# Delta-rule keys left unnormalised, with norms from the Gram diagonal as factors per token, in a hybrid attention / DeltaNet / expert block

## Time and profile before

| | before |
|---|---|
| timed runs | 691.04 us (688.41 to 697.57) |
| profiled execution, slowest core | 691.5 us |
| spans of the 8 cores | 671.6 to 691.5 us |
| PE busy | 493.8 us, 71% |
| DVE busy | 335.3 us, 48% |
| ACT busy | 166.2 us, 24% |
| POOL busy | 253.4 us, 37% |
| granted TensorE clock, dies 0 and 1 | 0.856, 0.856 |
| PE busy, 130 to 197 us (core of pair 1) | 62.39 of 67.00 us, clock 0.95 |
| PE busy, 330 to 440 us | 97.44 of 110.00 us, clock 0.98 |
| PE busy, 440 to 691 us | 117.53 of 251.00 us, DMA share 0.88 |

### The profile page before, as it was taken

The page is one execution under the profiler, slowest core; times in us unless marked ns, Lnnn a source line. Parts: engine busy times, 40 slices in busy tenths (PEclk is TensorE's granted clock), DMA queues, the critical chain, the costliest instruction groups (busy, mean ns, idle before and its releaser), DMA issues. The chain is left out here.

```text
span 691.5 us, 10347 instructions; the slowest of 8 cores (671.6 to 691.5 us)
## 1 busy us (share of the span) xinstructions
PE 493.8 (71%) x4080; PEld 314.1 (45%) x4080; DVE 335.3 (48%) x805; ACT 166.2 (24%) x306; POOL 253.4 (37%) x231
## 2 busy tenths in 40 slices
PE   3796299998998999898699988873362235333555
PEld 1374178576886678666576754542110001000111
DVE  3863834455355555554133421258667284333432
ACT  3444421146223441542542211120102010000000
POOL 1423905113511250131114000037577647777620
PEclk9897689999898999999999999997587657655568
DMA  8616160714310250119200219859799979999992
GB/s 247 212 66 195 39 241 36 243 62 154 122 33 31 74 202 3 62 42 349 98 2 13 110 45 361 292 212 319 284 298 364 329 238 276 322 314 320 326 329 107
DMA packets 30847, 127.42 MB, mean 184 GB/s; under 512 B 4408, under 2 KB 5176, under 8 KB 27088
## 3 DMA queue, kind: packets, MB, share of 16 engines
q0 software_dynamic: 18432, 67.12, 29.7%
q1 hardware_dynamic: 12368, 59.65, 25.1%
HBM read 126.47 MB, written 0.28 MB: 183 GB/s over the span
## 5 line engine op out<-in xcount | busy, mean ns | idle before, releaser
L97 POOL TENSOR_TENSOR w_lo<-late,w_hi 128x1024 fp32r<-128x1024 f32 x24 | 57.0, 2379 | 163.2 <-ACT w_hi L91 163.2
L1566 PE MATMUL ps<-out_w,pf_spread 128*64 128x512 f32 x160 | 55.7, 833 | 70.5 <-DVE pf_spread L1752 40.5
L1741 DVE SCALAR_TENSOR_TENSOR pf_product<-query_w,pf_h_rows 128x1024 f32<-128x1024 f32 x57 | 68.4, 1223 | 60.1 <-DMA query_w<-in_down,pf_index 44.2
L1493 POOL DMA_INDIRECT query_w<-in_down,pf_index x57 | 62.8, 1102 | 85.2 <-DVE pf_rest L1709 48.3
L53 PE MATMUL ps<-h_lo,w_hi 128*128 128x512 f32 x160 | 77.5, 484 | 22.6 <-ACT mb_x L505 8.8
L54 PE MATMUL ps<-h_hi,w_lo 128*128 128x512 f32 x160 | 66.4, 415 | 0.0
L55 PE MATMUL ps<-h_hi,w_hi 128*128 128x512 f32 x160 | 66.3, 414 | 0.0
L1566 PEld LDWEIGHTS ps<-out_w,pf_spread 128*64 128x64 f32 x160 | 12.8, 179 | 112.7 <-DVE pf_spread L1752 45.3
L1566 PE MATMUL ps<-pf_up_rest,pf_spread 128*64 128x512 f32 x96 | 33.0, 819 | 37.1 <-DVE pf_spread L1752 25.3
L1498 POOL DMA_INDIRECT out_w<-in_up,pf_index x40 | 46.3, 1157 | 12.3 <-issue 12.0
L53 PEld LDWEIGHTS ps<-h_lo,w_hi 128*128 128x128 f32 x160 | 32.4, 202 | 40.5 <-issue 22.3
(11 more groups left out here) (269 smaller groups left out, 934.4 us busy)
## 6 DMA issues: line engine op xcount, KB each, us to landing
late<-in_w_small SPq DMA_DIRECT2D x18, 1024.0 KB, 5.5
late<-in_w_kv SPq DMA_DIRECT2D x24, 512.0 KB, 9.2
late<-in_w_proj SPq DMA_DIRECT2D x3, 2048.0 KB, 9.2
out_w<-in_w_out SPq DMA_DIRECT2D x2, 2048.0 KB, 13.0
query_w<-in_w_query SPq DMA_DIRECT2D x2, 2048.0 KB, 23.1
late<-in_w_query SPq DMA_DIRECT2D x2, 2048.0 KB, 14.5
mb_x<-in_xT SPq DMA_DIRECT2D x4, 512.0 KB, 6.7
late<-rows_dram SPq DMA_DIRECT2D x8, 256.0 KB, 9.2
```

Source lines behind the costliest of these rows:

```text
L97: pool.tensor_tensor(self.part(self.lo, m), self.part(self.raw, m), self.part(self.hi, m).bitcast(F32), ALU.subtract).then_inc(self.lo_mad ...
L1493: pool.indirect_dma_start(down_slot(n), None, down_dram, rows(n)).then_inc(down_in[n % DOWN_RING], 16)
L1566: ins = pe.matmul(ps[halves[half], bank, part], x, weights[:, columns[half]][:, part], start=first, stop=last)
L1741: dve.scalar_tensor_tensor(out=product[:, n % 2, :], in0=down_slot(n), scalar=1.0, in1=h_rows[:], op0=ALU.mult, op1=ALU.mult, accum_out=do ...
```

```diff
@@ -164,7 +164,8 @@
         x_in = sb("x", [P, KD, TOK])
         squares = sb("squares", [P, KD, TOK])
         raw_k, y_k, var_k, raw_v = (x_in[:, 2 * n:2 * n + 2, :] for n in range(4))
-        vT, kT = squares[:, 0:2, :], squares[:, 2:4, :]
+        vT = squares[:, 0:2, :]
+        keys_of = (y_k, squares[:, 2:4, :])
         gain = sb("gain", [P, KD])
         qT = sb("qT", [P, 2, OWN])
         qdT = sb("qdT", [P, 2, 2, OWN])
@@ -190,6 +191,10 @@
         egl = own_rows[:, 2 * HEADS * OWN:].rearrange("p (h c) -> p h c", c=NT)
         gate_n = sb("gate_n", [P, PAIRS, HD])
         norm_row = sb("norm_row", [P, HD])
+        key_sum = sb("key_sum", [P, 2, NT])
+        key_inv = sb("key_inv", [P, 2, NT])
+        key_ln = sb("key_ln", [P, 2, NT])
+        key_norm = sb("key_norm", [P, 2, NT])
         o_raw = sb("o_raw", [P, HD])
         osq = sb("osq", [P, HD])
         o1 = sb("o1", [P, HD])
@@ -260,7 +265,7 @@
         gate_made = sem("gate_made")
         both = lambda names: [f"{n}_{x}" for n in names for x in X]
         CHUNKS = list(range(NT - 1, -1, -1))
-        pe_front = Steps(sem("pe_front"), ["k0", "q0", "k1", "q1", "v0", "sums_k0", "sums_k1", "sums_q", "v1", "m0", "m1"])
+        pe_front = Steps(sem("pe_front"), ["k0", "q0", "k1", "q1", "v0", "sums_q", "v1", "m0", "m1"])
         pe_core = Steps(sem("pe_core"),
                         both(["turn_k"]) + both(["gram"]) + both(["T0"]) + both(["turn_v"])
                         + both([f"{s}{l}" for l in range(1, LEVELS + 1) for s in ("AxT", "TxP")])
@@ -300,8 +305,9 @@
         small = Stream(ctx, nc, "mbs", [w_small[n] for n in range(len(tiles))], 2,
                        late[:, 1].rearrange("p (s k) (b c) -> p s (k b) c", s=2, c=P), freed)
         act_front = Steps(sem("act_front"), ["raw_k0", "raw_q0", "raw_k1", "raw_q1", "silu_k0", "silu_q0", "silu_k1",
-                                             "square_k0", "square_k1", "silu_q1", "square_q", "ln_k0", "raw_v0", "ln_k1",
-                                             "ln_q", "root_k", "root_q", "raw_v1", "decay", "silu_v0", "silu_v1", "merged"])
+                                             "silu_q1", "raw_v0", "square_q", "ln_q", "root_q", "decay", "raw_v1", "silu_v0",
+                                             "silu_v1", "merged"])
+        act_keys = Steps(sem("act_keys"), ["ln", "norm"])
         act_core = Steps(sem("act_core"), both(["k_tok", "v_tok"]))
         act_decay = Steps(sem("act_decay"), ["rate", "e", "ln", "inv", "egc", "egl", "bcol", "ecols"])
         act_k = Steps(sem("act_k"), ["k", "sq", "ln", "root"])
@@ -311,12 +317,10 @@
         act_asked = Steps(sem("act_asked"), ["q", "sq", "ln", "root", "turned"])
         act_tail = Steps(sem("act_tail"), ["raw", "square_o", "ln_o", "root_o"])
         TAPS = [(t, x, s) for t, x in (("k", 0), ("q", 0), ("k", 1), ("q", 1), ("v", 0), ("v", 1)) for s in range(1, CONV)]
-        KEYS_AT = len(TAPS) - (CONV - 1)
-        dve_front = Steps(sem("dve_front"), [f"{t}{x}_tap{s}" for t, x, s in TAPS[:KEYS_AT]] + ["k0", "k1"]
-                          + [f"{t}{x}_tap{s}" for t, x, s in TAPS[KEYS_AT:]])
+        dve_front = Steps(sem("dve_front"), [f"{t}{x}_tap{s}" for t, x, s in TAPS])
         pool_front = Steps(sem("pool_front"), ["diff0", "diff1", "own0", "own1", "masked0", "masked1", "q0", "q1", "qd0", "qd1"])
         dve_core = Steps(sem("dve_core"),
-                         [f"{n}_{x}" for x in X for n in ("A", "attn")] + both(["A0", "TT0", "T0"])
+                         both(["sum"]) + ["inv"] + [f"{n}_{x}" for x in X for n in ("A", "attn")] + both(["A0", "TT0", "T0"])
                          + [n for l in range(1, LEVELS) for n in both([f"P{l}"])
                             + [f"{s}{l}_{x}" for x in X for s in ("T", "TT")]]
                          + both([f"P{LEVELS}", f"T{LEVELS}"])
@@ -522,43 +526,35 @@
 
             def front(f):
                 for x in X:
-                    evacuate("k", x, f, F0, TOK, 0, raw_k[:, x], y_k[:, x])
+                    evacuate("k", x, f, F0, TOK, 0, raw_k[:, x], keys_of[f % 2][:, x])
                     if f or x:
                         split(f, x)
                     evacuate("q", x, f, F1, BACK + OWN, BACK, raw_q[:, x], y_q[:, x])
                     if f == 0:
                         (decays, decay_exps)[x]()
-                silu("k", 0, f, y_k[:, 0])
+                silu("k", 0, f, keys_of[f % 2][:, 0])
                 silu("q", 0, f, y_q[:, 0])
-                silu("k", 1, f, y_k[:, 1])
-                for x in X:
-                    own(f"silu_k{x}", f)
-                    act.activation(raw_k[:, x], y_k[:, x], ACT.Square).then_inc(act_front.sem, 1)
+                silu("k", 1, f, keys_of[f % 2][:, 1])
                 silu("q", 1, f, y_q[:, 1])
                 if f == GATES_F:
                     act.wait_ge(gate_used, 4)
                     act.activation(gate_n[:].rearrange("p j e -> p (j e)"), ps[:, F1, :], ACT.Silu).then_inc(gate_silu, 1)
+                evacuate("v", 0, f, F0, TOK, 0, raw_v[:, 0], vT[:, 0])
                 own("silu_q1", f)
                 act.activation(sq_q[:], y_q[:], ACT.Square).then_inc(act_front.sem, 1)
                 ln_and_exp()
-                for x in X:
-                    act.wait_ge(pe_front.sem, pe_front.after(f"sums_k{x}", f))
-                    act.activation(var_k[:, x], ps[:, F1, :], ACT.Ln, bias=biases[:, 0:1]).then_inc(act_front.sem, 1)
-                    if x == 0:
-                        evacuate("v", 0, f, F0, TOK, 0, raw_v[:, 0], vT[:, 0])
-                        split(f, 2)
+                split(f, 2)
                 act.wait_ge(pe_front.sem, pe_front.after("sums_q", f))
                 act.activation(var_q[:].rearrange("p x t -> p (x t)"), ps[:, F1, 0:2 * OWN], ACT.Ln,
                                bias=biases[:, 0:1]).then_inc(act_front.sem, 1)
                 own("ln_q", f)
-                act.activation(var_k[:], var_k[:], ACT.Exp, scale=-0.5).then_inc(act_front.sem, 1)
                 act.activation(var_q[:], var_q[:], ACT.Exp, bias=biases[:, 1:2], scale=-0.5).then_inc(act_front.sem, 1)
                 if f == 0:
                     column_exps()
-                evacuate("v", 1, f, F0, TOK, 0, raw_v[:, 1], vT[:, 1])
                 act.wait_ge(pool_front.sem, pool_front.after("masked1", f))
                 act.activation(decay[:], decay[:], ACT.Exp)
                 act.activation(decay_q[:], decay_q[:], ACT.Exp).then_inc(act_front.sem, 1)
+                evacuate("v", 1, f, F0, TOK, 0, raw_v[:, 1], vT[:, 1])
                 split(f, 3)
                 for x in X:
                     silu("v", x, f, vT[:, x])
@@ -665,6 +661,12 @@
                 for j in range(PAIRS):
                     outputs(j)
 
+            def key_norms(p):
+                act.wait_ge(dve_core.sem, dve_core.after("sum_1", p))
+                act.activation(key_ln[:], key_sum[:], ACT.Ln).then_inc(act_keys.sem, 1)
+                act.wait_ge(act_keys.sem, act_keys.after("ln", p))
+                act.activation(key_norm[:], key_ln[:], ACT.Exp, scale=0.5).then_inc(act_keys.sem, 1)
+
             def raw_outputs(p):
                 act.wait_ge(pe_core.sem, pe_core.after("out", p))
                 act.copy(o_raw[:], ps[:, LOWER[1], OUT]).then_inc(act_tail.sem, 1)
@@ -675,7 +677,7 @@
                 act.wait_ge(act_tail.sem, act_tail.after("ln_o", p))
                 act.activation(ovar[:], ovar[:], ACT.Exp, scale=-0.5).then_inc(act_tail.sem, 1)
 
-            for steps in (act_front, act_core, act_decay, act_band, act_root, act_exp, act_pT, act_v, act_o, act_asked, act_tail):
+            for steps in (act_front, act_core, act_keys, act_decay, act_band, act_root, act_exp, act_pT, act_v, act_o, act_asked, act_tail):
                 steps.open(act)
             w.hi_made.open(act)
             ln_and_exp()
@@ -695,8 +697,10 @@
             act.activation(rate[:], consts["a_log"][:], ACT.Exp).then_inc(act_decay.sem, 1)
             w.high(act, 0, (1,))
             front(0)
+            ln_and_exp()
             for p in range(PAIRS):
                 token_major(p)
+                key_norms(p)
                 if p + 1 < PAIRS:
                     front(p + 1)
                 else:
@@ -755,12 +759,12 @@
 
             class Front(Fill):
                 FIRST = ["k0"] * KD + ["q0", "k1", "q0"] + ["k1"] * 3 + ["q1"] + ["k1"] * 4 + ["q1"]
-                REST = (["v0"] * KD + ["sums_k0"] + ["v1"] * 2 + ["sums_k1"] + ["v1"] * 3 + ["sums_q"] + ["v1"] * 3
+                REST = (["v0"] * KD + ["v1"] * 5 + ["sums_q"] + ["v1"] * 3
                         + ["m0"] * 2 + ["m1"] * 2)
                 FREED = {"k0": ("raw_v1", -1), "q0": ("merged", -1), "k1": ("raw_k0", 0), "q1": ("raw_q0", 0), "v0": ("raw_k1", 0),
-                         "sums_k0": ("raw_q1", 0), "v1": ("raw_v0", 0), "sums_k1": ("ln_k0", 0), "sums_q": ("ln_k1", 0),
+                         "v1": ("raw_v0", 0), "sums_q": ("raw_q1", 0),
```

(61 more changed lines are left out.)

## The result

The changed kernel takes 688.05 us (median of 20 runs, 683.69 to 692.19) against 692.69 us for the kernel before, timed beside it. The ratio is 0.995, 95% interval 0.9927 to 0.9972: faster by some 3.5 us by the ratio (the medians differ by 4.6), less than half of the 8 us forecast. Some executions of every kernel are longer by over 1.5%, or with a lower granted clock on one half of the chip, and the ratios and mean spans leave these out. The mean span of the eight cores is 676.2 us (17 runs) against 681.2 us before, that of the slowest core 685.7 against 689.4 us. The two figures for the kernel before come from 12 runs timed later, beside most of the experiments; seven runs of it on another chip gave 680.0 and 692.5 us, so these differences are rougher than the ratio.

The account below looks back on a forecast made before the run. TensorE, nearly always busy until about 425 us, was taken to bound the kernel: shortening its row of work shortens the kernel. Terms 11 + 7 + 2 - 9 - 3 = 8 us gained; predicted 682.5 us, range 674 to 690.

Parts of the forecast that it names:

- First pair: First pair's front: without the held key product, the triangle mask starts near 85.3 instead of 96.20, about 11 us gained.
- The key sums on TensorE: Later pairs: the eight column sums over keys held TensorE 10.3 us; removing the six beyond the first front gains some 7.
- The new chain: VectorE after the last Gram product: 7.2 us instead of 3.3, so TensorE waits about 3 in three pairs, 9 lost.
- The second value projection behind the first: Value projections: the second, now directly behind the first, waits for its bank to be emptied, 3 us lost.
- The pair's end: End of each pair: no key product there any more, 2 us gained.
- Passing through to the end: Mixer to expert stage: the 8 us sum reaches the kernel's end, since the expert stage starts when the mixer is done.
- the later pairs: Pairs after the first: 7 us gained from key sums and 2 at the pair's end, against 9 and 3 lost.

## Why the gain was real but less than half of the forecast

The main cause of the measured outcome: in the first pair VectorE had been held about 13 to 15 us, on six of the eight cores, behind an unbroken run of GpSimd instructions, and removing the key product, the instruction that was held, did not remove the hold. It passed to the next instruction with two operands in SBUF, a convolution tap (13.07 us instead of 0.75), which the program puts ahead of the new sums. So the start of the triangle's first step on TensorE (T0) came 3.0 us earlier on the mean of the cores (98.3 to 95.3 us), not 11. With those taps moved behind the sums and products T0 came at 91.0 and the kernel took 679.82 us, ratio to before 0.9877 (0.9777 to 0.9977); with GpSimd's 4.6 us mask addition left out T0 came at 90.0 and the kernel took 679.83 us, ratio 0.9808 (0.9721 to 0.9895). The changed kernel as it is has 0.995 (0.9927 to 0.9972). The second main error is the work taken off TensorE, the column sums over keys: 7 us of gain were counted for it, and putting it back cost some 2 us of the mixer and nothing in the kernel's time.

Point by point:

1. First pair, forecast 11 us: this step failed. Its reading of the held product was right, and so was that the triangle's mask, also with two SBUF operands, could be held. It overlooked the three taps of the second value half, which VectorE reaches in order before the sums. The kernel before shows them on core 0, directly behind the held product:

```profile
85.78 2.31 DVE L1187 SCALAR_TENSOR_TENSOR mb_squares<-mb_x,c_conv,mb_squares 128x511 f32<-128x511 f32 x3
```

   With these taps moved behind the products, T0 started 3.8 us after the end of GpSimd's run on every core; before it was 13.1 to 14.2 on the six held cores. So nearly 10 of the 11 us were to be had on a held core, but with the taps ahead, where T0 starts 8.3 to 8.4 us after the run's end, only about 5 were. The step also took core 0 for all: on the other two cores of the kernel before the key product ran in 0.7 us an instruction, just ahead of GpSimd's run, and T0 started 1.9 us after the run's end. There the change lost 6.5 us, counted in this way, as T0 now starts 8.3 us after it as on the rest (T0 at 93.9 and 93.0 before, 96.3 and 96.6 after). Which cores escape depends on the execution: with the mask addition left out of the kernel before, it was cores 2 and 5.

2. Which instructions are held: with the taps out of the way, sums and products that read PSUM and one SBUF tile kept 0.29 us through GpSimd's 2.35 and 4.60 us instructions, while taps with both operands in SBUF waited. The Trainium skill, "SBUF — State Buffer", section "SBUF: two separate sides" with its part "Who interferes with whom", says that a VectorE instruction with two SBUF inputs contends for a shared port pair with a GpSimd instruction that reads SBUF, that whichever starts first keeps the pair for its whole instruction while the other fully blocks, and that a VectorE instruction with at most one SBUF input, outside the 2-port modes, does not contend. The traces agree on which instructions are held and which are not, but the measured hold can be longer than one GpSimd instruction: one tap stayed in flight until the last of several in a row ended (86.59 and 86.64 us).

3. The key sums on TensorE, forecast 7 us: failed in size. They held TensorE 1.82 us for each pair, 5.5 for the three, and put back alone they moved the mixer's end by 0.9 us, at equal granted clock by some 2. The forecast read a busy share of 92 to 98% as "every microsecond of work counts"; by whole stages it was 90 to 96% on core 0 before, and most of the work put back did not show.

4. The new chain, forecast 9 us lost as 3 us in each of three pairs: mechanism right, size a little off. TensorE waited 2.5 us in each of two pairs; in the last pair no such wait is in the profile. With one sum for each head instead of four, and A made by 2 instructions instead of 8, this wait fell from 5.1 to 2.2 us and the kernel to 681.58 us. The sums follow each other in 0.21 us, faster than the 0.34 us assumed; four products of A take 1.13 us, 0.28 each. The forecast had no term for TensorE's new wait for R with its second factor, 1.7 us in all.

5. The second value projection behind the first, forecast 3 us lost: wrong in sign. TensorE's waits for the emptied value bank fell from 6.0 to 1.9 us. By the program's order the reason is that ScalarE no longer has the key squares, the logarithm over the keys and their wait for TensorE ahead of that evacuation; no run tests this alone. The pair's end, forecast 2 us gained, gave 2.4.

6. Passing through to the end: right. In the two profiled executions the mixer ended 7.2 us earlier (411.5 to 404.3 on the mean of the cores) and the mean core 7.7 us earlier (684.0 to 676.3). The profiled execution of the kernel before was longer than its average, though: over all the runs compared the mean core gained 5.0 us and the slowest one 3.7.

7. The granted clock moved too, and no step of the forecast had it. In the stage of pair 1 it was 0.93 before and 0.985 after on the mean of the cores, in the stage ahead of it 0.98 before and 0.94 after. Between cores with the same clock the stage of pair 1 shrank by about 3 us, not 7.0 (73.7 to 70.6 at 0.95, 72.1 to 69.3 at 0.98), and the stage ahead of it grew by about 1.2, not 4.0 (67.8 to 69.0 at 0.97).

So the later pairs, forecast as a loss of 3 us, gained 4.2 in the profile (313.2 to 309.0 us from the first T0 to the mixer's end), by the stages at equal clock about 3 (an estimate), and the first pair gained 3 instead of 11. The two errors partly cancelled; that the mixer's end moved by 7.2 us in this one pair of executions, close to the 8 forecast, is luck. The time forecast, 682.5 us, is also half a microsecond below what the forecast's own sum gives (691.0 less 8).

## What to carry to other kernels

When one engine's instruction is held by another's, ask which instruction meets the hold next once it is gone, in program order, and ask it for every core. In the changed kernel the hold lasted as long as GpSimd's run, and time was won only by shortening that run or by putting what is held off the path. Moving the run can just move the payment: the mask addition put one pair later made T0 4.7 us earlier and pair 1's stage 3.7 us longer. A nearly full engine is no proof that its work sets the pace: 5.5 us of matmuls put back cost some 2. And stages are compared at the same granted clock, or a part of the difference is the clock's.

## What the runs showed of the hardware that was not expected

A single VectorE tap with both operands in SBUF stayed in flight for 13.07 us, through three weight splits, the scaled queries, another split and the mask addition on GpSimd, and ended within 0.1 us of the last, on all eight cores of the changed kernel. It got no turn in between. That is not so everywhere. On core 2 of the kernel before the two engines took turns:

```profile
74.71 2.69 DVE L1187 SCALAR_TENSOR_TENSOR mb_squares<-mb_x,c_conv,mb_squares 128x511 f32<-128x511 f32 x1 [0.38 <-ACT mb_x L505]
...
79.58 2.78 POOL L97 TENSOR_TENSOR w_lo<-late,w_hi 128x1024 fp32r<-128x1024 f32 x1
...
80.20 2.71 DVE L1187 SCALAR_TENSOR_TENSOR mb_squares<-mb_x,c_conv,mb_squares 128x509 f32<-128x509 f32 x1
```

Each tap took about 2.7 us, the length of one weight split, and GpSimd's splits took up to 2.8 us instead of 2.3. On core 1 the first tap took 7.91 us, through three splits, and then ran while GpSimd's scaling of the queries took 1.63 us instead of 0.58. What decides between turns and a hold for the whole run is open.

Where TensorE ran slowly also moved. After it had idled 7.99 us ahead of T0, its 64-column steps took 1.97 us for 32 on core 0, where the kernel before took 1.15; the kernel before had idled 13.75 us ahead of the transposes instead, and its slow steps were the transposes (1.94 us for 8, against 1.03 after). In both kernels the slow steps stood behind the idle time, and the change moved it to another place: the stage from T0 to the next pair's keys was granted 0.94 after and 0.98 before, and took 71.2 us for 67.2. Part of that is a longer wait for gate weights (2.0 us for 0.5 on core 0). That the idle time causes the lower clock was not tested.
